# First tile's norms ahead of the samples' carried rows, which move into the down weights' room; four cast blocks issued first

### What is the reference?

```python
def layer(x, pos, rg_h0, rg_buf, ssd_h0, ssd_buf, p):
    x = x + 0.5 * rmsnorm(swiglu(rmsnorm(x, p['n_ffn1_pre']), p['ffn1_wg'], p['ffn1_wu'], p['ffn1_wd']),
                          p['n_ffn1_post'])
    mix, new = mixer(rmsnorm(x, p['n_mix_pre']), pos, rg_h0, rg_buf, ssd_h0, ssd_buf, p)
    x = x + rmsnorm(mix, p['n_mix_post'])
    x = x + 0.5 * rmsnorm(swiglu(rmsnorm(x, p['n_ffn2_pre']), p['ffn2_wg'], p['ffn2_wu'], p['ffn2_wd']),
                          p['n_ffn2_post'])
    return x, new

def swiglu(x, wg, wu, wd):
    return (jax.nn.silu(x @ wg) * (x @ wu)) @ wd

def causal_conv(x, buf, w, b):
    L = x.shape[1]
    xc = jnp.concatenate([buf.astype(x.dtype), x], axis=1)   # buf: the carried rows
...
```

### What does the change do?

On SyncE the loads of rows 1 to 3 of the first tile are issued ahead of those of the carried rows. TensorE and ScalarE turn and evict the carried rows after the first tile's norms and ahead of its first gate matmul. `W0`, `W1`, `W2` and `SCB` lie in the room of `WD`, so GpSimd waits for the store of `SCF` before it issues the down casts, and ScalarE waits for it no more. GpSimd issues four blocks of gate and up casts first, not two.

```diff
--- before.py
+++ after.py
@@ -174,7 +174,7 @@
     XMO = a.get([128, 1024], BF16)
     F["NW"] = [a.get([128, 1024]) for _ in range(3)]
 
-    a = Arena(GUB + WDB)
+    a = Arena(GUB)
     W0 = a.get([128, 4096]); W1 = a.get([128, 1024]); W2 = a.get([128, 1024])
     SCB = a.get([128, 2048])
     assert a.off <= ARN
@@ -382,10 +382,22 @@
                 ins = pe.transpose(BANKB[7][:, c * 128:c * 128 + P], F["XMB"][0:P, c * 128:(c + 1) * 128], IDB[0:P, 0:P])
             ins.then_inc(*PEd.up(("xmp", r.i)))
 
+        def rows_in():
+
+            pe.wait_ge(*W0d.at("rows0"))
+            for q in range(12):
+                rows, n, c = (W1, 48, q) if q < 2 else (W2, 16, q - 2) if q < 4 else (W0, 48, q - 4)
+                p = bank(q % 4, (ACTd, ("fm", q)))
+                for ci in range(4):
+                    ins = pe.transpose(p[:, ci * 48:ci * 48 + n], rows[0:n, (4 * c + ci) * 128:(4 * c + ci + 1) * 128], ID[0:n, 0:n])
+                ins.then_inc(*PEd.up(("fmp", q)))
+
         def ffn(ph):
             wgu, wdn = (WGU2d, WD2d) if ph else (WGUd, WDd)
             for r in FT[0]:
                 ffn_T(ph, r)
+            if not ph:
+                rows_in()
             for t in range(4):
                 pe.wait_ge(*ACTd.at("xnt", ph, FT[t][-1].i))
                 n = len(FT[t])
@@ -781,19 +793,8 @@
                     ins = pe.transpose(BANKB[4 + half][:, ci * 128:ci * 128 + P], Q["XDD"][0:P, cc * 128:(cc + 1) * 128], IDB[0:P, 0:P])
                 ins.then_inc(*PEd.up(("sytp", half)))
 
-        def rows_in():
-
-            pe.wait_ge(*W0d.at("rows0"))
-            for q in range(12):
-                rows, n, c = (W1, 48, q) if q < 2 else (W2, 16, q - 2) if q < 4 else (W0, 48, q - 4)
-                p = bank(q % 4, (ACTd, ("fm", q)))
-                for ci in range(4):
-                    ins = pe.transpose(p[:, ci * 48:ci * 48 + n], rows[0:n, (4 * c + ci) * 128:(4 * c + ci + 1) * 128], ID[0:n, 0:n])
-                ins.then_inc(*PEd.up(("fmp", q)))
-
         pe.wait_ge(*CSTd.at("const"))
         pe.wait_ge(*PLd.at("setup"))
-        rows_in()
         ffn(0)
         PEd.mark("endA")
         all_done(pe, "endA")
@@ -821,6 +822,13 @@
 
 
     def scalar_program(a):
+        def rows_in():
+            for q in range(12):
+                n, off = (48, 192 * q) if q < 2 else (16, 384 + 64 * (q - 2)) if q < 4 else (48, 512 + 192 * (q - 4))
+                a.wait_ge(*PEd.at("fmp", q))
+                a.activation(out=SCB[:, off:off + 4 * n].rearrange("p (c t) -> p c t", c=4), in_=BANK[q % 4][:, 0:192].rearrange("p (c t) -> p c t", c=4)[:, :, 0:n],
+                             func=AF.Copy).then_inc(*ACTd.up(("fm", q)))
+
         def ffn(ph):
             def sqn(r):
                 a.wait_ge(*NXd.at(ph, r.i))
@@ -1201,12 +1211,7 @@
                     a.activation(out=Q["JK"][0:P, 0:256], in_=Q["Y"][0:P, g * 256:(g + 1) * 256], func=AF.Square, accum_out=Q["GS"][0:P, g:g + 1]).then_inc(*ACTd.up(("sgs", g)))
 
         a.wait_ge(*CSTd.at("const"))
-        for q in range(12):
-            n, off = (48, 192 * q) if q < 2 else (16, 384 + 64 * (q - 2)) if q < 4 else (48, 512 + 192 * (q - 4))
-            a.wait_ge(*PEd.at("fmp", q))
-            a.activation(out=SCB[:, off:off + 4 * n].rearrange("p (c t) -> p c t", c=4), in_=BANK[q % 4][:, 0:192].rearrange("p (c t) -> p c t", c=4)[:, :, 0:n],
-                         func=AF.Copy).then_inc(*ACTd.up(("fm", q)))
-        a.wait_ge(*SCFd.at("scf"))
+        a.wait_ge(*PLd.at("setup"))
         ffn(0)
         ACTd.mark("endA")
         all_done(a, "endA")
@@ -1720,8 +1725,9 @@
             for r in FT[0]:
                 rsn(r)
             if not ph:
-                for j in range(2, 11):
+                for j in range(4, 11):
                     cast_ffn1(j, False)
+                g.wait_ge(*SCFd.at("scf"))
                 for j in range(11):
                     cast_ffn1(j, True)
             for t in range(4):
@@ -1932,7 +1938,7 @@
                 elif h == "o":
                     rso(t, j)
 
-        for j in range(2):
+        for j in range(4):
             cast_ffn1(j, False)
         g.wait_ge(*DVEd.at("setup"))
         g.memset(SS[:], 0.0).then_inc(*PLd.up())
@@ -2154,14 +2160,14 @@
         q.dma_start(out=ID[:, :], in_=consts_d[:, C_ID:C_ID + 128]).then_inc(*CSTd.up(("const",)))
         for i, row in enumerate((0, 1, 2)):
             q.dma_start(out=F["NW"][i], in_=nv[row:row + 1, :].partition_broadcast(128).rearrange("p a b -> p (a b)")).then_inc(*(NWd.up((0,)) if i == 2 else NWd.up()))
+        for r in FT[0][1:]:
+            nx_load(0, r)
         for k in range(3):
             q.dma_start(out=W1[k * 16:(k + 1) * 16, :], in_=src[:, k, :]).then_inc(*W0d.up())
             q.dma_start(out=W0[k * 16:(k + 1) * 16, :], in_=ssc[:, k, :]).then_inc(*W0d.up())
         q.dma_start(out=W2[0:16, :], in_=srh).then_inc(*W0d.up(("rows0",)))
         q.wait_ge(*ACTd.at("fm", 11))
         q.dma_start(out=SCF, in_=SCB).then_inc(*SCFd.up(("scf",)))
-        for r in FT[0][1:]:
-            nx_load(0, r)
         ffn(0)
         all_done(q, "endA")
         q.wait_ge(*XMd.now())
```

### Where does the old version spend its time?

How to read it: one execution, slowest core, us unless ns; L and a number is a source line. 1 busy time by engine, 2 the same in 40 slices (tenths; PEclk the granted TensorE clock), 3 DMA queues, 4 the chain that set the end, 5 groups by cost and what they waited for, 6 DMA issues and landing times.

```text
span 3142.2 us, 49206 instructions; the slowest of 8 cores (3125.5 to 3142.2 us)
## 1 busy us (share of the span) xinstructions
PE 2332.7 (74%) x14378; PEld 1251.5 (40%) x14378; DVE 1453.9 (46%) x2435; ACT 1324.9 (42%) x2625; POOL 846.0 (27%) x1375
## 2 busy tenths in 40 slices
PE   2879897917775789667885688658455437999988
PEld 1334343414443445344443344334244223444444
DVE  0122322216876777676776677554345301212222
ACT  1121322116775667556775577656322121212211
POOL 2211211214554555343443344322100000000000
PEclk9989999958887899888998899879767558999999
DMA  7986654698454455424433333346587334201101
GB/s 132 157 128 88 114 81 91 79 153 118 113 114 95 101 127 132 121 85 133 125 115 100 110 104 111 123 134 218 161 244 218 101 123 158 68 27 68 60 25 47
DMA packets 297152, 361.43 MB, mean 115 GB/s; under 512 B 126758, under 2 KB 226094, under 8 KB 295436
## 3 DMA queue, kind: packets, MB, share of 16 engines
q1 hardware_dynamic: 140108, 293.73, 28.8%
q0 software_dynamic: 156784, 64.56, 19.4%
HBM read 368.34 MB, written 101.19 MB: 149 GB/s over the span
## 4 chain that ended last, share of the span: by engine, by line
PE 49%; DVE 15%; DMA 12%; issue 8%; POOL 8%; ACT 4%; SPq 2%; DVEq 1%; another core or an unknown queue 1%; POOLq 0%; ACTq 0%
PE bank L403 10%; PE bank L406 10%; PE bank L430 7%; PE bank L450 6%; PE bank L601 3%; DVE arena L1319 2%; DMA arena<-mscr 2%; PE bank L587 2%; DMA arena<-xp 2%; POOL arena L1811 1%; DMA arena<-sss 1%; PE bank L580 1%; DMA x<-arena 1%; PE bank L593 1%; DVE arena L1363 1%
## 5 line engine op out<-in xcount | busy, mean ns | idle before, releaser
L450 PE MATMUL bank<-arena 128*128 128x512 bf16 (+1 forms) x1920 | 434.5, 375 | 175.7 <-DMA arena<-xms 112.0
L1319 DVE SCALAR_TENSOR_TENSOR arena<-arena 128x512 f32<-128x512 f32 (+1 forms) x600 | 470.2, 784 | 201.7 <-ACT arena L938 126.3
L403 PE MATMUL bank<-arena 128*128 128x512 bf16 x1408 | 347.0, 391 | 51.4 <-DVE arena L1261 20.2
L1290 DVE TENSOR_TENSOR arena<-arena,bank 128x512 bf16<-128x512 f32 x176 | 121.1, 688 | 549.2 <-PE bank L406 549.2
L430 PE MATMUL bank<-arena 128*128 128x512 bf16 (+1 forms) x1496 | 333.1, 382 | 24.4 <-DMA arena<-wd 16.5
L406 PE MATMUL bank<-arena 128*128 128x512 bf16 x1408 | 338.6, 384 | 0.0
L885 ACT ACTIVATE arena<-bank 128x512 f32<-128x512 f32 x176 | 105.0, 597 | 523.8 <-PE bank L403 523.8
L450 PEld LDWEIGHTS bank<-arena 128*128 128x128 bf16 x1920 | 169.4, 104 | 362.1 <-issue 238.4
L430 PEld LDWEIGHTS bank<-arena 128*128 128x128 bf16 (+1 forms) x1496 | 145.9, 99 | 202.1 <-issue 36.3
L403 PEld LDWEIGHTS bank<-arena 128*128 128x128 bf16 x1408 | 136.4, 100 | 216.1 <-issue 70.1
L1636 POOL TENSOR_SCALAR rs<-ss 128x1 f32<-128x1 f32 (+2 forms) x134 | 29.6, 221 | 667.8 <-ACT arena L830 430.1
(11 more groups left out here) (247 smaller groups left out, 4066.8 us busy)
## 6 DMA issues: line engine op xcount, KB each, us to landing
arena<-uscr SPq DMA_DIRECT2D x160, 512.0 KB, 4.1
arena<-mscr SPq DMA_DIRECT2D x80, 640.0 KB, 4.6
arena<-x SPq DMA_DIRECT2D x48, 512.0 KB, 4.5
arena<-xp SPq DMA_DIRECT2D x32, 512.0 KB, 6.7
x<-arena SPq DMA_DIRECT2D x32, 512.0 KB, 5.4
o_sss<-arena SPq DMA_DIRECT2D x16, 1024.0 KB, 5.9
uscr<-win POOLq DMA_DIRECT2D x48, 256.0 KB, 6.1
arena<-w2s SPq DMA_DIRECT2D x22, 512.0 KB, 9.0
```

The lines of the kernel that those rows point to most:

```text
L403: ins = pe.matmul(pg[:, :], F["WG"][j][:, k, o:o + 128], F["XNT"][:, k, :], start=k == 0, stop=k == 7)
L450: ins = pe.matmul(p[:, 0:t.T], slot[:, k * 256 + off:k * 256 + off + 128], X[:, k, 0:t.T], start=k == 0, stop=k == 7)
L1290: v.tensor_tensor(out=F["HT"][:, fc, :], in0=F["SG"][fc % 2], in1=BANK[2 * (fc % 2) + 1][:, :], op=ALU.mult).then_inc(*DVEd.up(("ht", ph, ...
L1319: v.scalar_tensor_tensor(out=xc[:, 0:T_], in0=wk[:, kk * sh:kk * sh + T_], scalar=PF[:, base + kk:base + kk + 1], in1=xc[:, 0:T_], op0=ALU ...
```

### How fast was the old version?

| | before |
|---|---|
| time, median of 3 runs | 3157.79 us (3141.48 to 3256.71) |
| profiled execution | 3143.26 us, span 3142.2 us |
| spans of the 8 cores | 3125.5 to 3142.2 us |
| PE busy | 2332.7 us (74%) |
| DVE / ACT / POOL busy | 1453.9 / 1324.9 / 846.0 us |
| PE busy, 0 to 60 us | 0.00, 4.09, 2.56, 2.02 us in 15 us each |
| PE busy, 60 to 80, 80 to 100, 100 to 150, 150 to 200 us | 14.86, 20.00, 45.39, 32.33 us |
| granted clock in the same four | 1.00, 1.00, 0.97, 0.76 |

### What was predicted before the run?

Before the first tile the prediction saw a serial chain of carried rows and norms as the bound, then casts. The first down product ending 32 us sooner, taken as 26 for contention, led from 3143 to 3117 us, range 3098 to 3146.

### What happened to the run time?

The edit saved 0.55% of the run time.

| | before | after |
|---|---|---|
| time, median of 20 runs | 3161.93 us | 3148.98 us |
| ratio of the comparable runs | | 0.9945, 95% interval 0.9923 to 0.9967 |

The kernel became faster by 0.55%, some 17 us of 3150 (10 to 24 by the interval), where 26 us were forecast; the median of after lies 3 us above the range.

A forecast was written before the change was run, and what follows sets the result against it.

The forecast's parts named there:

- Step 1: Ahead of the first tile: carried rows in at 50 us, turned at 57, first matmul about 9 us sooner than 66.16.
- Step 2: GpSimd ahead of the first tile: casts of the seven remaining gate and up blocks start at about 45 us, not 61.8.
- Step 3: Gate and up casts: 9 us a block puts them in at 108 us, the down weights at about 143, not 177.4.
- Step 4: Contention of the carried rows' loads, the casts and the mixer's casts: only a general allowance, 32 us taken as 26.
- its 32: First row's down product: ends near 152 us instead of 184.5, a gain of 32 us before the allowance for contention.
- Step 5: First row's down product, from the profile rows of core 2: ends near 152 us, where before it ended at 184.5.
- Step 6: Whole kernel: 26 us taken from the profiled time, from 3143 to 3117 us.

### Why was the prediction wrong in size, and right in its main mechanism?

**The main cause.** Ahead of the change the first tile ended when its down weights had been cast, and the cast queue had stood idle from about 32 us, when its first two blocks were in, to 60 us, when GpSimd had done the roots of the first tile and issued the rest: on the core read the DMA share was 0.37 and 0.22 in 30 to 45 and 45 to 60 us. The change fills two thirds of that gap, from 30.8 us without a packet of casts to 10.7. The first down product ends 18.9 us sooner (181.0 to 162.1, means over cores), and 16.8 us of that reach the second tile, 14.1 the end of the profiled spans; the kernel is 0.9945 of before. The 18.9 can be taken apart with the kernels that have one part alone (four blocks first with the norms behind the carried rows; norms first with two blocks):

- The remaining casts start 8.2 us sooner (60.4 to 52.3).
- Two blocks fewer are left then. Two pairs of kernels that differ in this, each by the time from that start to the end of the first down product, give 120.5 against 105.6 us and 124.1 against 109.8: 14.9 and 14.3 us, 14.6 in the mean.
- The carried rows, their store above all, now lie in the remaining casts' traffic: 3.6 and 4.3 us dearer in two pairs that differ in the order of norms and carried rows, 3.9 in the mean.

8.2 + 14.6 - 3.9 is 18.9 us. As the two prices are means over the same four kernels, this sum closes by itself. A kernel outside it bears it out: with the carried rows left out its casts start at 51.6 us, 105.6 us behind that (seven blocks left, no carried rows in the way) make 157.2, and 157.0 was measured. And six blocks first, which leave the cast queue no gap, started TensorE 4.4 us later than the change did and ended the product 3.8 us sooner.

**Step 1, the first matmul nine us sooner: missed, and off the path.** It came 1.1 us sooner (64.9 to 63.8). The carried rows were put in at 50 us. Their loads stand behind the fourth row's, which waits until the third row is scaled: they are issued from 44.1 us on, and the last, issued at 46.9, takes 9.8 us, to 56.6 on the core read, though hardly a cast moves before 54. But this start does not set the end: norms first with only two blocks started TensorE at 57.6, and the second tile came at 207.0; the whole change started it at 63.8, and the second tile came at 199.5; six blocks first at 68.2, and 195.2.

**Step 2, the remaining casts start at 45 us: the step that failed.** They started at 52.3. That they start 4 us ahead of the last row's eviction was right (49 and 45 forecast, 56.2 and 52.3 measured, the means of cores 0 to 3); what was late is that row. Of the 7 us, 3.4 are the first row, put at 15 and normed at 18.4, since it waits for the norm weights until 15 us and is turned and evicted after that. Another 2.1 are the prediction's own sum: from 15 us on, two loads of 10, one of 3.65 and 12.4 us of other work for three rows (as in the kernel before) make 51, not 49. The last 1.8 are the loads: 25.4 us for the three, where 23.65 were allowed (on the core read 9.1, 9.7 and 4.9, as allowed). By this term the forecast had 16.8 us (61.8 to 45), the chip 8.2. It also left a gap: the four blocks were in at 44.4 us, and with the rest issued at 45 the queue would hardly have stood idle.

**Step 3, nine us a block: too dear.** It was read from the start of the casts to TensorE's wait for the last block, an interval that holds the start-up and the other traffic too. The difference of two kernels, one with nine and one with seven blocks left, gives 7.3 us a block, so the two blocks were worth 14.6 us and not 18.

**Step 4, no price for the carried rows in the casts' way.** The prediction named contention and took 6 us off its 32 for it in general, but no term was worked out. It is 4 us. Steps 2 to 4 are 8.6, 3.4 and 3.9 us too much, 15.9 in all. The forecast's two cast terms, 16.8 and 18, make 34.8; by going down from there to 26 it had given back 8.8 of this without naming what for, and the 7.1 between 26 and 18.9 are left.

**Step 5, one core read for all.** The rows were those of the slowest core, whose first down product ended at 184.5 us, where the mean of the cores has 181.0. On that core the gain in the first product was 24.4 us, near the 26 forecast; over the cores it was 18.9. That nearness is luck: this core's casts also started later than forecast (51.0), but it gained 13.6 us behind their start, where the mean gained 10.7.

**Step 6, the time to start from: what put the median outside the range.** 26 us were taken from the profiled execution's 3143.3, one of the shortest of the kernel before (20 executions took 3141.5 to 3274.9), but the median before is 3158 us of three executions and 3162 of twenty, 15 to 19 more. The gain of 17 taken from 3143 would be 3126, inside the range of 3098 to 3146; the median of 3149.0 lies 3 us above it. A range for a median has to hold the distance between a profiled execution and that median.

**What held.** The 4.4 us wait for the last gate and up block is gone, the down weights still come last and in pieces, and most of the gain went through to the end (14.1 of 18.9 us in the profiled spans). Of the other 4.8, 2.1 are gone before the second tile's first gate matmul; where they went was not looked into.

**The two parts alone.** Four blocks first with the norms behind the carried rows gave 1.7 us at the second tile (ratio 0.9987, not to be told from none); norms first with two blocks gave 9.3 us (0.997, 0.9939 to 1.0001, not told from none either, nor from the whole change). Together they gave 16.8 at that point, more than the sum of 11.0. With the old order, on the core read, the extra casts run into the carried rows' store (10.6 us for 3.97) and the second row's load (8.2 us for 3.87), which delays the remaining casts by 10.4 us (mean of the cores). With the norms first the same two blocks delay them by 5.4 us (46.8 to 52.3).

### What carries over to other kernels?

Where an engine waits for weights in pieces, ask when the queue that brings them stood idle and what held its next issue; as long as that queue comes last, a sooner start of the engine that waits gains nothing: with norms first and two blocks TensorE started 7.3 us sooner than before and waited 18.3 us for the down weights, not 16.5 (core 2). Look at that queue alone: the share of all DMA engines was 1.14 from 45 to 52 us while the casts moved nothing, and two more blocks first closed the gap. Price one unit of queued work by the difference of two kernels, not by an interval that holds a start-up and other traffic. And when a serial chain of loads is put beside bulk traffic, its loads grow, so check what each link of it releases.

### What was not expected of the hardware?

On core 2 a 512 KB row load took 3.4 to 3.9 us on quiet DMA engines and 8.2 to 10.9 us beside casts, and the 1 MB store 3.97 against 10.6, though they are issued by SyncE and the casts by GpSimd. The Trainium skill, page "DMA: Bandwidth & Descriptors", section "Queues, rings and completion order", says that each DMA engine takes turns between the queues that have work for it, a packet at a time. The traces agree as far as they go: the loads are neither stopped until the casts are done nor untouched, but take two to three times as long.

The row loads' growth did not depend on how many blocks were queued: with two blocks first, core 2's second row took 10.9 us, when they were still under way, and its third 3.5, when they were done; with four blocks both took 9.1 and 9.7, with six 10.9 and 9.9. More casts first make more of the loads slow, not each of them slower.

In the stretch from 150 to 200 us core 2's granted clock was 0.76 before and 0.90 after. It is a mean of the two levels, 1.2 and 2.4 GHz, and it was lowest where TensorE had waited in eight pieces for the down weights. Little of the gain is clock: the 24 matmuls behind the last piece took 7.06 us before and 6.78 after, where 24 at full clock take 5.3 (44 in 9.66), so 0.3 of this core's 24.4 us; the slower matmuls ahead of them each end in a wait for the next piece.
